# Expert weights split 2048 columns at a time, the low part in the place of the raw weights, and prompt rows combined once in two pairs

## The chip, the cores and the metric

The kernel runs on one core of a Trainium2 chip. The metric is the device time of one execution in microseconds (us). Differences below are given against the median of the kernel before, 2580.86 us.

## The reference: what is computed

One inference step of a two-layer trunk on 512 latent and 128 prompt tokens of width 1024. Each layer is a token mixer (retention in the first, latent attention in the second) followed by a mixture of 16 experts. The change is in the mixture only:

```python
affinity = jax.nn.softmax((h @ w_router).astype(jnp.float32), axis=-1)
gate, idx = lax.top_k(jnp.swapaxes(affinity, 1, 2), cap)
xe = jax.vmap(lambda hb, ib: hb[ib])(h, idx)
a = jnp.einsum('becd,edf->becf', xe, w_gate)
u = jnp.einsum('becd,edf->becf', xe, w_up)
ye = jnp.einsum('becf,efd->becd', jax.nn.silu(a) * u, w_down) * gate[..., None].astype(h.dtype)
return jax.vmap(lambda yb, ib: jnp.zeros((n, d), yb.dtype).at[ib.reshape(-1)].add(yb.reshape(-1, d)))(ye, idx)
```

Every expert takes 64 of the latent tokens and 16 of the prompt tokens (80 rows), and has three matrices of 1024 x 1024 in fp32. All results go back to their tokens and are summed there.

## The kernel before, in words

**Arithmetic.** Weights and tokens are split into a high part (rounded to `fp32r`, a format that TensorE multiplies fast) and a low part (raw minus high). A product is three `fp32r` products: high x high, low weight x high token, high weight x low token.

**Units and parts.** A weight *unit* is 128 partitions x 2048 columns (1 MB, two k-slices of a matrix). It is loaded by the SP queue into one of four raw places (`RAW_W`, `RAWS`). Half a unit, 1024 columns, is a *part*. ScalarE (ACT) copies each part into `W_HI` (`split_hi`), VectorE (DVE) writes `W_LO = RAW_W - W_HI` (`split_lo`), both in rings of six parts (`SPLITS`), and TensorE (PE) makes six matmuls of 512 columns from a part (`part`), after which it counts up the semaphore `used`. ACT may write part i only when `used` says that part i-6 is done. A raw place is loaded anew when its `lo` is done. ACT and DVE run five parts (`AHEAD`) ahead of PE.

**Turns.** Experts are taken in pairs; a *turn* works on pair p, with both `up`s (gate and up matrices, 16 parts each), and both `down`s (8 parts each), shifted so that the second expert of pair p-1 is finished within turn p. A layer has a first turn, six turns in a loop, a last turn, and a tail (the last `down`, then `combine`). In every turn but the first, between the parts of the second `up`, PE also *combines* pair p-1: the matrices `CT` of zeros and ones spread the rows `YE_HI` and `YE_LO` to tokens. There are five token tiles t (four latent, one prompt), each in two halves of 512 columns in the PSUM banks 6 and 7, and between two tiles PE does two parts of `up`. DVE adds each half to `YB2` (`accumulate`). PE waits on `c_ev` before it writes a half anew.

**Order by hand.** Each engine runs its own program in this written order, and engines meet only by semaphores. In `turn`, `split_until(n)` means: split on until `AHEAD` beyond part n. On DVE the stretch that matters is `hidden_lo`, `expert_out_lo` (the low part of the expert's output, one instruction for 64 latent rows and one for 16 prompt rows), then for each tile `split_until(down_b + 9 + 2 t)` and `accumulate(t)`. On ACT it is `hidden` (HTE_HI), `expert_out` (YE_HI, two instructions), then further splits. `down_b` is the place where the second `up` begins. Both engines wait there for PE, and PE's first `combine` comes eight parts behind it.

**Tail.** After the last `down` DVE and ACT make `YE_LO` and `YE_HI` of the last expert, PE combines five tiles with no work in between, and `update` adds the result to `X` (norm, gate), tile by tile on DVE.

## Time and profile before

| | before |
|---|---|
| time, median of 3 runs | 2580.86 us (2577.29 to 2583.99) |
| profiled execution | 2578.82 us, its span 2577.0 us |
| PE busy | 2324.0 us, 90% of the span |
| DVE, ACT busy | 1793.2 us (70%), 1304.5 us (51%) |
| mean share of the 16 DMA engines in 797 to 1400 us | 0.87, at 326 GB/s |

The span is one execution from its first to its last instruction. The mixtures lie at about 795 to 1442 us and 1920 to 2562 us. Busy times of engines overlap each other, so they don't sum to the span. PE's busy time has modelled ends (matmuls are pipelined), so its waits are read from starts. The granted clock stands as a share of TensorE's 2.4 GHz.

### The profile page before, as it was taken

To read this page: it belongs to the slowest core of one execution; us is meant where nothing else is said; L and a number is where in the kernel's file an instruction comes from. 1 tells how busy PE (TensorE), PEld (TensorE's weight loads), DVE (VectorE), ACT (ScalarE), POOL (GpSimd) and SP (SyncE) were. 2 spreads that over 40 slices of the span, in tenths; PEclk is the share of its full clock that TensorE was granted. 3 is DMA by queue.
4 is the path that set the end of the run, shared out by engine and by line. 5 is a ranking of instruction groups with operands and counts; after the bars stand their busy time and mean duration, and the time that the engine had idled before them with its cause. 6 is when DMAs were issued, how large, how long until landed. Compare 5 with 4: busy or idle time off the path is not lost.

```text
span 2577.0 us, 28840 instructions
## 1 busy us (share of the span) xinstructions
PE 2324.0 (90%) x9896; PEld 1537.3 (60%) x9896; DVE 1793.2 (70%) x2348; ACT 1304.5 (51%) x1698; POOL 336.5 (13%) x229
## 2 busy tenths in 40 slices
PE   6999999999957999999998688998859999999995
PEld 2867868678634666666665355554436666666663
DVE  3665655656657999999998512332368999999996
ACT  3222212222235877778776323332238778777773
POOL 1000000000021122112111200000221113231102
PEclk9999999999977999999999789999979999999997
DMA  7443435434236988998887210000138998888892
GB/s 250 131 123 108 148 96 164 131 115 141 90 129 221 354 319 312 348 344 330 322 314 264 87 68 0 34 1 1 63 119 316 349 350 332 333 327 315 331 343 88
DMA packets 167646, 529.04 MB, mean 205 GB/s; under 512 B 13525, under 2 KB 22282, under 8 KB 167306
## 3 DMA queue, kind: packets, MB, share of 16 engines
q1 hardware_dynamic: 162954, 515.35, 55.5%
q0 software_dynamic: 2304, 8.39, 0.9%
q10 hardware_dynamic: 2304, 4.20, 0.4%
q8 instruction: 52, 0.85, 0.1%
q14 instruction: 32, 0.26, 0.0%
HBM read 516.72 MB, written 11.17 MB: 205 GB/s over the span
## 4 chain that ended last, share of the span: by engine, by line
PE 70%; DVE 12%; issue 6%; DMA 5%; ACT 5%; POOL 1%; SPq 0%; ACTq 0%; DVEq 0%
PE ps L1511 67%; DVE W_LO L1321 6%; PE ps L1514 3%; DMA RAW_W<-in_moe_w_down_dram 3%; DMA RAW_W<-in_moe_w_gate_dram 2%; ACT YE_HI L290 1%; ACT GATE L853 1%; ACT W_HI L290 1%; DVE YE_LO L1339 1%; DVE B L1366 1%; POOL SMALL L560 1%; DVE IDX L1296 1%; DVE MIXREG L1295 0%; POOL SMALL L559 0%; DVE B L1099 0%
## 5 line engine op out<-in xcount | busy, mean ns | idle before, releaser
L1321 DVE TENSOR_TENSOR W_LO<-RAW_W,W_HI 128x1024 fp32r<-128x1024 f32 x768 | 901.4, 1220 | 81.6 <-ACT W_HI L290 75.1
L290 ACT ACTIVATE W_HI<-RAW_W 128x1024 fp32r<-128x1024 f32 x768 | 779.0, 1055 | 286.4 <-PE ps L1511 166.4
L1511 PE MATMUL ps<-W_HI,XET_HI 128*80 128x512 f32 x1024 | 331.9, 406 | 37.9 <-DVE W_LO L1321 18.6
L1511 PE MATMUL ps<-W_LO,XET_HI 128*80 128x512 f32 x1024 | 326.7, 401 | 0.0
L1511 PE MATMUL ps<-W_HI,XET_LO 128*80 128x512 f32 x1024 | 325.5, 400 | 0.0
L1511 PEld LDWEIGHTS ps<-W_HI,XET_HI 128*80 128x80 f32 x1024 | 153.2, 152 | 125.6 <-DVE W_LO L1321 26.8
L1511 PEld LDWEIGHTS ps<-W_LO,XET_HI 128*80 128x80 f32 x1024 | 155.9, 152 | 89.4 <-issue 7.7
L1511 PEld LDWEIGHTS ps<-W_HI,XET_LO 128*80 128x80 f32 x1024 | 154.8, 151 | 87.7 <-issue 6.0
L1070 DVE SCALAR_TENSOR_TENSOR ADA_SUM<-ADA_RAW,NCOL,ADA_SUM 128x512 f32<-128x512 f32 x280 | 191.3, 747 | 0.1
L1511 PE MATMUL ps<-W_HI,HTE_HI 128*80 128x512 f32 x512 | 164.7, 403 | 11.2 <-issue 11.2
L1511 PE MATMUL ps<-W_LO,HTE_HI 128*80 128x512 f32 x512 | 160.1, 394 | 0.0
L1511 PE MATMUL ps<-W_HI,HTE_LO 128*80 128x512 f32 x512 | 160.1, 394 | 0.0
L1511 PE MATMUL ps<-W,B 128*128 128x512 f32 (+1 forms) x400 | 153.6, 544 | 2.9 <-issue 1.6
L1078 DVE TENSOR_TENSOR RING_LO<-RING_RAW,RING_HI 128x1024 fp32r<-128x1024 f32 x64 | 77.5, 1222 | 78.0 <-ACT RING_HI L290 77.6
L290 ACT ACTIVATE HEADS_F<-ps 128x512 f32<-128x512 f32 (+1 forms) x52 | 32.8, 631 | 190.1 <-PE ps L1511 188.2
L622 POOL TENSOR_SCALAR CT<-STEP,MIXREG 128x512 fp32r<-128x512 f32 x16 | 25.5, 1592 | 789.4 <-PE ps L1511 789.3
L1511 PE MATMUL ps<-RING_HI,HTH 128*128 128x512 f32 x320 | 128.0, 400 | 0.0
L1511 PE MATMUL ps<-RING_HI,HTL 128*128 128x512 f32 x320 | 126.3, 395 | 0.0
L290 ACT ACTIVATE RING_HI<-RING_RAW 128x1024 fp32r<-128x1024 f32 x64 | 65.8, 1052 | 119.1 <-DMA RING_RAW<-in_ret_w_out_dram 88.5
L1511 PE MATMUL ps<-RING_LO,HTH 128*128 128x512 f32 x320 | 126.0, 394 | 0.0
L1473 DVE TENSOR_REDUCE REGION<-ps 128x1 f32<-128x640 f32 (+1 forms) x40 | 28.7, 718 | 138.0 <-PE ps L1511 138.0
L623 POOL TENSOR_SCALAR CT<-STEP,MIXREG 128x128 fp32r<-128x128 f32 x16 | 121.7, 7607 | 0.0
(218 smaller groups left out, 3584.2 us busy)
## 6 DMA issues: line engine op xcount, KB each, us to landing
RAW_W<-in_moe_w_gate_dram SPq DMA_DIRECT2D x128, 1024.0 KB, 5.3
RAW_W<-in_moe_w_up_dram SPq DMA_DIRECT2D x128, 1024.0 KB, 6.1
RAW_W<-in_moe_w_down_dram SPq DMA_DIRECT2D x128, 1024.0 KB, 7.2
ADA_RAW<-in_ada_w_dram SPq DMA_DIRECT2D x80, 512.0 KB, 3.7
RING_RAW<-in_ret_w_in_dram SPq DMA_DIRECT2D x48, 512.0 KB, 4.2
W<-in_ada_w_dram SPq DMA_DIRECT2D x4, 2048.0 KB, 14.2
RING_RAW<-in_ret_w_out_dram SPq DMA_DIRECT2D x16, 512.0 KB, 4.6
...
```

What stands on the lines that cost most here:

```text
L290: return nc.scalar.activation(out, in_, ACT.Copy, scale=scale)
L560: nc.gpsimd.tensor_tensor(out[:, t], ms[:, t], NHALF[:, t], ALU.pow).then_inc(ready, 1)
L623: nc.gpsimd.tensor_scalar(CT[:, NLAT, :], STEP1[:, 0:P], PRG[:, 0, pair:pair + 1], None, ALU.is_equal).then_inc(MS_["ct"], 1)
L853: last = nc.scalar.activation(XET[:, :, k, 0:CAP], src, ACT.Identity, scale=scale_col(layer, 1, k, 0), bias=shift_col(layer, 1, k, 0))
L1070: V_.scalar_tensor_tensor(total, w, NCOL[:, at:at + 1], total, ALU.mult, ALU.add).then_inc(ada2_mac, 1)
L1078: V_.tensor_tensor(RING_LO[:, N % RING], RING_RAW[:, N % RING], RING_HI[:, N % RING].bitcast(F32), ALU.subtract).then_inc(ring_lo, 1)
L1296: V_.max_index(IDX[0:NE, r:r + 8], best, WK[0:NE, lo:hi])
L1321: V_.tensor_tensor(W_LO[:, slot], RAW_W[:, (place + i) // 2 % RAWS, at:at + PART], W_HI[:, slot].bitcast(F32), ALU.subtract).then_inc(MS_[ ...
L1339: last = V_.scalar_tensor_tensor(v(YE_LO[to, u, :]), ps[lo:hi, 4:6, :], gates[to, 1, bass.ds(pair, 1)], v(YE_HI[to, u, :].bitcast(F32)), A ...
L1473: chain.link(V_.tensor_reduce(RMX[:, n % 2:n % 2 + 1], src, AX, ALU.max))
L1511: return T.matmul(out, lhsT, rhs, start=first, stop=last)
L1514: return T.transpose(out, in_, IDENT[0:n, 0:n])
```

## The change

There are eight places (`WSLOTS`) of 2048 columns for raw weights, and `W_LO` lies in the same memory: DVE writes the low part of a unit over the raw unit. `W_HI` has four places (`HSLOTS`) of 2048 columns. ACT and DVE split a whole unit with one instruction, three units ahead of PE. A place is loaded anew when PE has used the unit in it. A `combine` of a tile writes both banks, and DVE adds it with one instruction of 1024 columns. The prompt rows of an expert are no longer split: they are kept in plain fp32 in `YEP` (four groups of 16 rows, for the four experts of two pairs), and `combine_prompt` adds them with two plain fp32 matmuls in every second turn (`par` 0) and once in the tail. The loop now runs three times over two turns. Some small tensors move to other memory.

```diff
-RAWS, SPLITS = 4, 6
-AHEAD = SPLITS - 1
+WSLOTS, HSLOTS = 8, 4
+AHEAD = HSLOTS - 1
...
                 if not fresh:
-                    sp.wait_ge(MS_["lo"], 2 * (layer * UNITS + base + i - RAWS + 1))
+                    sp.wait_ge(MS_["used"], 2 * (layer * UNITS + base + i - WSLOTS + 1))
...
+                if fresh and not layer and i == WSLOTS - 1:
+                    sp.wait_ge(ada2_tr, NT * HEADS)
...
-                        if place + i >= SPLITS:
-                            act.wait_ge(MS_["used"], b["used"] + base + i - SPLITS + 1)
-                        at = i % 2 * PART
-                        act_copy(W_HI[:, (place + i) % SPLITS], RAW_W[:, unit % RAWS, at:at + PART]).then_inc(MS_["hi"], 1)
+                        if place + i >= HSLOTS:
+                            act.wait_ge(MS_["used"], b["used"] + 2 * (base + i - HSLOTS + 1))
+                        act_copy(W_HI[:, (place + i) % HSLOTS], RAW_W[:, slot]).then_inc(MS_["hi"], 1)
...
-                    act_copy(YE_HI[at:at + CAP, 0, :].rearrange("p (a n) -> p a n", a=2), ps[0:CAP, 4:6, :], RG[at:at + CAP, 1, bass.ds(pair, 1)])
-                    act_copy(YE_HI[at:at + CAPP, 1, :].rearrange("p (a n) -> p a n", a=2), ps[CAP:ROWS, 4:6, :],
-                             PRG[at:at + CAPP, 1, bass.ds(pair, 1)]).then_inc(MS_["y_ev"], 1)
+                    act.wait_ge(MS_["zero"], b["zero"] + 1)
+                    at, atp = 64 * odd, 64 * par + 32 * odd
+                    act_copy(YE_HI[at:at + CAP, :].rearrange("p (a n) -> p a n", a=2), ps[0:CAP, 4:6, :], RG[at:at + CAP, 1, bass.ds(pair, 1)])
+                    act_copy(YEP[atp:atp + CAPP, :].rearrange("p (a n) -> p a n", a=2), ps[CAP:ROWS, 4:6, :],
+                             PRG[atp:atp + CAPP, 1, bass.ds(quad, 1)]).then_inc(MS_["y_ev"], 1)
...
                     def split_until(done):
                         nonlocal at
-                        split_lo(base, place, at, done + AHEAD)
-                        at = done + AHEAD
+                        split_lo(base, place, at, (done + 1) // 2 + AHEAD)
+                        at = (done + 1) // 2 + AHEAD
...
-                    for lo, hi, u, gates in ((0, CAP, 0, RG), (CAP, ROWS, 1, PRG)):
-                        to = slice(at, at + hi - lo)
-                        last = V_.scalar_tensor_tensor(v(YE_LO[to, u, :]), ps[lo:hi, 4:6, :], gates[to, 1, bass.ds(pair, 1)],
-                                                       v(YE_HI[to, u, :].bitcast(F32)), ALU.mult, ALU.subtract)
-                    last.then_inc(MS_["y_lo"], 1)
+                    V_.scalar_tensor_tensor(v(YE_LO[at, :]), ps[0:CAP, 4:6, :], RG[at, 1, bass.ds(pair, 1)],
+                                            v(YE_HI[at, :].bitcast(F32)), ALU.mult, ALU.subtract).then_inc(MS_["y_lo"], 1)
...
+                def accumulate(pair, t):
+                    dve.wait_ge(MS_["c_mm"], b["c_mm"] + 4 * pair + t + 1)
+                    V_.tensor_tensor(YB2[:, t, :], ps[:, 6:8, :].rearrange("p a n -> p (a n)"), YB2[:, t, :], ALU.add).then_inc(MS_["c_ev"], 1)
...
+                def part(base, place, n, out, tokens, k):
+
+
+                    unit, at = n // 2, n % 2 * PART
+                    if n % 2 == 0:
+                        pe.wait_ge(MS_["lo"], b["lo"] + base + unit + 1)
...
+                    if t == 0:
+                        pe.wait_ge(MS_["ct"], b["ct"] + pair + 1)
+                        pe.wait_ge(MS_["y_lo"], b["y_lo"] + 2 * (pair + 1))
+                    else:
+                        pe.wait_ge(MS_["c_ev"], b["c_ev"] + 4 * pair + t)
+                    for half in range(2):
+                        for i, y in enumerate((YE_HI, YE_LO)):
+                            last = mm(ps[:, 6 + half, :], CT[:, t, :], y[:, half * HALF:(half + 1) * HALF], i == 0, i == 1)
+                    last.then_inc(MS_["c_mm"], 1)
+
+                def combine_prompt(pair, quad):
+
+                    pe.wait_ge(MS_["ctp"], b["ctp"] + quad + 1)
+                    pe.wait_ge(MS_["y_ev"], b["y_ev"] + 2 * (pair + 1))
+                    pe.wait_ge(MS_["c_ev"], b["c_ev"] + 4 * pair + 4)
+                    for half in range(2):
+                        last = mm(ps[:, 6 + half, :], CTP[:], YEP[:, half * HALF:(half + 1) * HALF], True, True)
+                    last.then_inc(MS_["cp_mm"], 1)
```

Where this shows first is DVE between the accumulates of the loop's turn. Before, two splits of 1024 columns stand between tile 0 and tile 1 (`B` is `YB2`, `ps` is PSUM):

```order
L1321 TENSOR_TENSOR W_LO<-RAW_W,W_HI 128x1024 [waits mix_hi]
L1364 ISA
L1366 TENSOR_TENSOR B<-ps,B 128x512 [waits mix_c_mm]
L1364 REGISTER_ALU
L1366 TENSOR_TENSOR B<-ps,B 128x512 [waits mix_c_mm]
L1319 REGISTER_ALU
L1321 TENSOR_TENSOR W_LO<-RAW_W,W_HI 128x1024 [waits mix_hi]
L1319 REGISTER_ALU
L1321 TENSOR_TENSOR W_LO<-RAW_W,W_HI 128x1024 [waits mix_hi]
L1364 REGISTER_ALU
L1366 TENSOR_TENSOR B<-ps,B 128x512 [waits mix_c_mm]
```

Of the changed kernel, the same place:

```order
L1326 TENSOR_TENSOR W_LO<-RAW_W,W_HI 128x2048 [waits mix_hi]
L1363 ISA
L1364 TENSOR_TENSOR B<-ps,B 128x1024 [waits mix_c_mm]
L1324 REGISTER_ALU
L1326 TENSOR_TENSOR W_LO<-RAW_W,W_HI 128x2048 [waits mix_hi]
L1363 REGISTER_ALU
L1364 TENSOR_TENSOR B<-ps,B 128x1024 [waits mix_c_mm]
```

An accumulate now stands behind one split of a whole unit, and that split waits for the whole unit's `W_HI`.

On PE, where tile 1 is combined, before (the last part ahead of it, then the tile):

```order
L1511 MATMUL ps<-W_HI,XET_LO 80x512 x2
L1821 ISA
L1511 MATMUL ps<-YE_HI,CT 128x512 [waits mix_c_ev]
L1511 MATMUL ps<-YE_LO,CT 128x512
L1821 REGISTER_ALU
L1511 MATMUL ps<-YE_HI,CT 128x512 [waits mix_c_ev]
L1511 MATMUL ps<-YE_LO,CT 128x512
```

And now:

```order
L1518 MATMUL ps<-W_HI,XET_LO 80x512 x2
L1828 ISA
L1518 MATMUL ps<-YE_HI,CT 128x512 [waits mix_c_ev]
L1518 MATMUL ps<-YE_LO,CT 128x512
L1518 MATMUL ps<-YE_HI,CT 128x512
L1518 MATMUL ps<-YE_LO,CT 128x512
```

The tile waited for half by half is now waited for once, for the accumulate of both halves.

In the tail DVE's ten halves have become four tiles and the prompt. Before:

```order
L1366 TENSOR_TENSOR B<-ps,B 128x512 [waits mix_c_mm] x10
L1124 SCALAR_TENSOR_TENSOR B<-B,SMALL,GATE 128x1024 [waits gate_ev,ru_rstd]
```

And now:

```order
L1341 SCALAR_TENSOR_TENSOR YE_LO<-ps,MIXREG,YE_HI 64x1024 [waits mix_y_ev]
L1364 TENSOR_TENSOR B<-ps,B 128x1024 [waits mix_c_mm] x4
L1368 TENSOR_TENSOR B<-ps,B 128x1024 [waits mix_cp_mm]
L1128 SCALAR_TENSOR_TENSOR B<-B,SMALL,GATE 128x1024 [waits gate_ev,ru_rstd]
```

The two halves of a tile could be written and added in turn; a whole tile takes both banks.

## Rows read from the trace of the kernel before

**Rows 1.** The page's chain of work that ended last, share by engine.

```profile
PE 70%; DVE 12%; issue 6%; DMA 5%; ACT 5%; POOL 1%; SPq 0%; ACTq 0%; DVEq 0%
```

**Rows 2.** Windows of two turns: busy us (instructions) per engine, clock, DMA, GB/s.

```profile
1052.90:1129.90 77.00, 73.76 (x333) 47.99 (x332) 72.17 (x71) 59.76 (x68) 18.24 (x5) 1.00 0.89 333
1206.80:1285.00 78.20, 75.13 (x334) 48.92 (x333) 72.58 (x72) 59.79 (x68) 11.55 (x4) 0.98 0.86 323
```

**Rows 3.** Timeline of PE from `down_b` on: start, length, operation [idle before].

```profile
1129.90 0.63 PE L1511 MATMUL ps<-W_HI,XET_HI 128*80 128x512 f32 x2
...
1136.38 0.61 PE L1511 MATMUL ps<-W_HI,XET_LO 128*80 128x512 f32 x2
1138.39 0.69 PE L1511 MATMUL ps<-W_HI,XET_HI 128*80 128x512 f32 x2 [1.39 <-DVE W_LO L1321]
...
1148.20 0.51 PE L1511 MATMUL ps<-YE_HI,CT 128*128 128x512 f32 x1 [1.72 <-DVE B L1366]
...
1152.15 0.39 PE L1511 MATMUL ps<-YE_HI,CT 128*128 128x512 f32 x1
```

**Rows 4.** Timeline of ACT at the same place.

```profile
1130.40 1.06 ACT L290 ACTIVATE W_HI<-RAW_W 128x1024 fp32r<-128x1024 f32 x1 [0.60 <-DMA RAW_W<-in_moe_w_gate_dram]
1131.37 0.75 ACT L290 ACTIVATE HTE_HI<-ps 128x320 fp32r<-128x320 f32 x2
1132.14 2.22 ACT L290 ACTIVATE YE_HI<-ps,MIXREG 64x1024 fp32r<-64x1024 f32 x2
```

**Rows 5.** Timeline of DVE at the same place.

```profile
1134.51 2.58 DVE L1339 SCALAR_TENSOR_TENSOR YE_LO<-ps,MIXREG,YE_HI 64x1024 fp32r<-64x1024 f32 x2 [0.24 <-ACT YE_HI L290]
1137.11 10.31 DVE L1321 TENSOR_TENSOR W_LO<-RAW_W,W_HI 128x1024 fp32r<-128x1024 f32 x9
1147.45 1.29 DVE L1366 TENSOR_TENSOR B<-ps,B 128x512 f32<-128x512 f32 x2
...
1152.12 2.55 DVE L1321 TENSOR_TENSOR W_LO<-RAW_W,W_HI 128x1024 fp32r<-128x1024 f32 x2
```

**Rows 6.** Waits of the whole span: total us, times, longest.

```profile
PE ps L1511 <- DVE B L1366: 21.8, 16, 1.8
...
PE ps L1511 <- DVE W_LO L1321: 18.6, 14, 2.9
```

**Rows 7.** Groups by shape (busy us, mean ns, idle before), then two timeline rows.

```profile
L1321 DVE TENSOR_TENSOR W_LO<-RAW_W,W_HI 128x1024 fp32r<-128x1024 f32 x768 | 901.4, 1220 | 81.6 <-ACT W_HI L290 75.1
L290 ACT ACTIVATE W_HI<-RAW_W 128x1024 fp32r<-128x1024 f32 x768 | 779.0, 1055 | 286.4 <-PE ps L1511 166.4 <-DMA RAW_W<-in_moe_w_gate_dram 48.7 <-DMA RAW_W<-in_moe_w_down_dram 41.8
L1359 DVE TENSOR_TENSOR MIXREG<-MIXREG,ps 80x1024 f32<-80x1024 f32 x32 | 38.8, 1212 | 2.8 <-ACT MIXREG L831 2.2
...
1126.97 0.82 DVE L1325 TENSOR_TENSOR XET_LO<-GATE,XET_HI 128x640 fp32r<-128x640 f32 x1
1123.84 0.73 ACT L290 ACTIVATE XET_HI<-GATE 128x640 fp32r<-128x640 f32 x1
```

**Rows 8.** Timeline of PE in the attention layer: plain fp32 matmuls.

```profile
1638.00 2.31 PE L1511 MATMUL ps<-W,B 128*128 128x512 f32 x5
```

**Rows 9.** Timeline of PE behind a wait of 1.73 us for DVE.

```profile
1226.77 1.05 PE L1511 MATMUL ps<-W_LO,XET_HI 128*80 128x512 f32 x2
```

**Rows 10.** Timeline of the first turn, between the two `up`s.

```profile
820.88 1.28 ACT L831 ACT_TABLE_LOAD   x1
...
824.50 0.71 PE L1511 MATMUL ps<-W_HI,XET_HI 128*80 128x512 f32 x1 [4.33 <-DVE MIXREG L1359]
```

**Rows 11.** Timeline of PE ahead of the last `down` of the first mixture.

```profile
1411.20 1.11 PE L1511 MATMUL ps<-W_HI,HTE_HI 128*80 128x512 f32 x2 [5.61 <-issue]
```

**Rows 12.** Timeline of the first mixture's tail: first combine, first and last accumulates.

```profile
1432.89 0.77 PE L1511 MATMUL ps<-YE_HI,CT 128*128 128x512 f32 x1 [5.64 <-DVE YE_LO L1339]
...
1434.12 0.69 DVE L1366 TENSOR_TENSOR B<-ps,B 128x512 f32<-128x512 f32 x1 [1.38 <-PE ps L1511]
...
1441.17 1.29 DVE L1366 TENSOR_TENSOR B<-ps,B 128x512 f32<-128x512 f32 x2 [0.23 <-PE ps L1511]
```

More of the change, by code:

```diff
@@ L124, in trunk @@
         with ExitStack() as mixture_memory:
-            RAW_W = sb("RAW_W", [P, RAWS, UNIT], mixture_memory)
-            W_HI = sb("W_HI", [P, SPLITS, PART], mixture_memory, F32R)
-            W_LO = sb("W_LO", [P, SPLITS, PART], mixture_memory, F32R)
+            RAW_W = sb("RAW_W", [P, WSLOTS, UNIT], mixture_memory)
+            sb("BEFORE_ROUTE", [P, 12672], mixture_memory)
+            ROUTE = sb("ROUTE", [P, 2, TOK], mixture_memory)
+        with ExitStack() as mixture_memory:
+            W_LO = sb("W_LO", [P, WSLOTS, UNIT], mixture_memory, F32R)
+            W_HI = sb("W_HI", [P, HSLOTS, UNIT], mixture_memory, F32R)
             XET_HI = sb("XET_HI", [P, 2, KD, ROWS], mixture_memory, F32R)
@@ L479, in mix_turn @@
                 for i, unit in enumerate(turn_units(p, first)):
-                    if first and i == RAWS:
+                    if first and i == WSLOTS:
                         store_rows(layer)
-                    mix_load(layer, base, place, i, unit, first and i < RAWS)
+                    mix_load(layer, base, place, i, unit, first and i < WSLOTS)
             def mix_all(layer):
@@ L876, in mix_act, with turn @@
                 split_tokens(0, 1, None)
-                def turn(p, first, last):
-                    base, place = first_part(p, first)
+                def turn(p, par, quad, first, last):
+                    base, place = first_unit(p, first)
                     up_a, down_b, up_b, down_a = turn_parts(first)
@@ L910, in mix_act @@
-                with act.Fori(1, PAIRS - 1) as p:
-                    turn(p, False, False)
-                turn(PAIRS - 1, False, True)
-                split_hi(*first_part(PAIRS, False), AHEAD, 2 * DOWN)
+                    hidden(2 * p + 1, 2 * base + down_a)
+                    expert_out(p, quad, 0, par, 2 * base + down_a)
+                turn(0, 0, 0, True, False)
+                with act.Fori(0, PAIRS // 2 - 1) as q:
+                    turn(2 * q + 1, 1, q, False, False)
+                    turn(2 * q + 2, 0, q + 1, False, False)
@@ L1394, in turn @@
                         expert_out_lo(p - 1, 1)
-                        for t in range(NT):
+                        for t in range(NLAT):
                             split_until(min(down_b + 9 + 2 * t, up_b))
-                            accumulate(p - 1, (t,))
+                            accumulate(p - 1, t)
+                        if not par:
+                            accumulate_prompt(quad - 1)
                     split_until(up_b)
@@ L1783, in gather, with up, down @@
                     last.then_inc(MS_["xg_tr"], 1)
[L1785 to L1790 removed]
+                def part(base, place, n, out, tokens, k):
+                    unit, at = n // 2, n % 2 * PART
+                    if n % 2 == 0:
+                        pe.wait_ge(MS_["lo"], b["lo"] + base + unit + 1)
+                    halves = W_HI[:, (place + unit) % HSLOTS, at:at + PART], W_LO[:, (place + unit) % WSLOTS, at:at + PART]
+                    for i, (x, w) in enumerate(((0, 0), (0, 1), (1, 0))):
                         for half in range(2):
[L1792 removed]
+                            last = mm(ps[0:ROWS, out + half, :], tokens[x][:, k, :], halves[w][:, half * HALF:(half + 1) * HALF],
                                       k == 0 and i == 0, k == KD - 1 and i == 2)
                     last.then_inc(MS_["used"], 1)
[L1796 removed]
+                def up(base, place, n, par, lo, hi):
                     tokens = (XET_HI[:, par], XET_LO[:, par])
                     for i in range(lo, hi):
[L1800 to L1802 removed]
+                        part(base, place, n + i, 2 * (i // 2 % 2), tokens, i // 4 * 2 + i % 2)
+                def down(base, place, n, lo, hi):
                     for i in range(lo, hi):
[L1804 removed]
+                        part(base, place, n + i, 4, (HTE_HI[:], HTE_LO[:]), i)
                 def hidden_tr(e):
@@ L1832, in mix_pe, with turn @@
                 pe.wait_ge(MS_["xp_ev"], b["xp_ev"] + 2)
-                def turn(p, first, last):
-                    base, place = first_part(p, first)
+                def turn(p, par, quad, first, last):
+                    base, place = first_unit(p, first)
                     up_a, down_b, up_b, down_a = turn_parts(first)
@@ L1850, in turn @@
                         pe.wait_ge(MS_["y_lo"], b["y_lo"] + 2 * p - 1)
-                        down(base + up_a, place + up_a, 0, 4)
+                        down(base, place, up_a, 0, 4)
                         if not last:
```

198 lines of the change are left out of this document (93 added, 105 removed).

## Prediction, made before the changed kernel was run

> **What bounds the kernel now.** I read the chain of waits first: PE holds 70% of it, DVE 12%, ACT and DMA 5% each [rows 1]. So PE's own work is the bound, and what another engine does counts only where PE waits for it. The windows of two turns say the same of the mixture: in 77.0 us PE is busy 73.8, DVE 72.2, ACT 59.8, and the DMA engines 0.89 of the time [rows 2]. DVE is almost as full as PE, and nothing has much slack.
>
> Then the timeline of one turn, counted from D, the moment at which PE starts the second `up` (1129.90). Thirty matmuls, five parts, take it to 1136.84, so a part is 1.388 us and a matmul 0.23 [rows 3]. PE waits twice: 1.39 us for `W_LO` at D + 8.5, and 1.72 us for an accumulate, ahead of tile 1, at D + 18.3 [rows 3]. Both have one source. At D, ACT should turn to HTE_HI and YE_HI, but it has waited 0.60 us for a weight transfer and still splits, so HTE_HI starts at D + 1.47 and YE_HI ends at D + 4.46 [rows 4]. DVE makes YE_LO until D + 7.2, then nine splits until D + 17.5, and only then the accumulate that tile 1 waits for [rows 5]. The table of waits has 21.8 us for DVE's accumulates and 18.6 us for `W_LO` [rows 6]: nearly all are these two places in the 14 turns that combine. Ends of pipelined matmuls hide about 0.16 us of each wait, so in starts the 28 waits are 40.4 + 4.5 = 45 us, 3.2 a turn.
>
> **Costs of the new instructions.** None of 2048 columns is in the trace. `W_LO` takes 1.22 us for 1024 columns, DVE's like subtraction 0.82 for 640 [rows 7]: 1.04 ns a column and 0.15 fixed, so 2.29 us for 2048. Nine in a row take 10.31, 1.146 each [rows 5], so in a row 2.2. Bounds: 2.13 (nothing fixed) and 2.44 (twice the old). `W_HI`: 1.055 and 0.73 us [rows 7] give 1.92; bounds 1.75 and 2.1. An accumulate of 1024 columns out of PSUM is like DVE's 80x1024 product, 1.21 [rows 7], against 1.29 for two halves [rows 5]. I take 2.2, 1.92, 1.21.
>
> **The turn afterwards.** *Transfers.* A place is now refilled when PE is done with it, eight units ahead; ACT wants the unit four units later, 11.1 us of PE's time. Four transfers can be under way where about three could be. I cost the refill at nothing: PE's work covers it, at 0.89 DMA share. If that cover were gone ACT would be 1.3 us late at D as now.
>
> *First wait.* ACT on time: HTE_HI at D + 0.2 (a hand-over is 0.24 [rows 5]), YE_HI done 2.99 us later [rows 4], D + 3.2. YE_LO is one instruction instead of two, half of 2.58 [rows 5]: D + 3.4 to 4.7. But the next unit's `W_HI` starts only behind YE_HI: ready at D + 5.1. Then, by the order of instructions, five splits stand ahead of the first accumulate, ten parts where there were nine: 5 x 2.2 = 11.0, D + 16.2, accumulate to D + 17.4. The wait for `W_LO` goes (unit 3 is needed at D + 8.3 and ready at 7.4). PE reaches tile 1 at 8 parts, tile 0 (4 x 0.23) and 2 parts: D + 14.8. It waits **2.6 us**, and what was two waits is one. Whatever is won on YE_LO is lost to the tenth part that now is split ahead of the accumulate.
>
> *A second wait, new.* The accumulate of tile 2 stands behind the split of a unit whose `W_HI` may be written only when PE has used the unit four places back. That unit is used up exactly when PE comes to tile 2. From there: hand-over 0.2, `W_HI` 1.92, `W_LO` 2.29, accumulate 1.21, hand-overs 0.1: 5.7 us. PE comes to tile 3 after one tile and two parts, 0.92 + 2.78 = 3.7. It waits **2.0 us**. With parts the same loop was 0.2 + 1.06 + 1.22 + 0.69 = 3.2, inside the 3.7, and PE shows no wait there (tile 2 follows tile 1 by 3.95, [rows 3]). The same loop bounds tile 1 as well (at D + 16.8), so the first wait can't fall under 2.0. Ahead of tile 2 there is none, since the first wait gave DVE the time, and none ahead of the prompt for the like reason. What is queued behind DVE's late accumulates is the next `hidden`, wanted 5 us later.
>
> Waits: 14 x 4.6 = 64 against 45: **+19.5**. Bounds: +11 (both at 2.0) and +38 (ACT late by 1.3 as now).
>
> **PE's own work.** A turn loses the prompt tile, 4 x 0.23 = 0.92, and every second turn but the first gets two plain fp32 matmuls. Five take 2.31 us [rows 8], at most 0.46 each. 14 x 0.92 less 6 x 0.92: **-7.4**.
>
> **The clock.** After the wait of 1.73 us in another turn PE's pairs of matmuls take 1.05 us, not 0.62 [rows 9]: the granted clock had dropped to the lower level, 1.2 GHz, for a while. Such a turn shows a clock of 0.98 and is 1.2 us longer than one with 1.00 [rows 2]; eight of the 14 turns show 0.98. Waits of 2.6 and 2.0 us will have it more often, I say 16 times in place of eight, at 1.2 us: **+10**. Bounds: 0 (eight, as now) and +24 (after each of the 28 waits).
>
> **First and last turns.** Between the two `up`s of the first turn PE waits 4.33 us [rows 10]: silu needs both banks, and ACT loads its table (1.28 [rows 10]). ACT was also late there; hand-over, table, silu (1.0) and DVE's product (1.21) still make 3.7. I take -0.5 in each layer, **-1**. Ahead of the last `down` PE waits 5.61 us [rows 11], in which one of the two YE_LO instructions goes: **-2.5** in both.
>
> **The tail.** Before, the halves overlap: from 1432.89 to 1442.46 (1441.17 + 1.29), the end of the last accumulate, 9.6 us [rows 12]. Now a tile is serial: its first two matmuls alone take 1.23 us to the accumulate [rows 12], two more 0.86 at the lower clock, accumulate 1.21: 3.3; at the full clock 2.6. Two of each and the prompt (2.4) make 14.2. It starts 1.3 earlier (one YE_LO). Nothing covers it, DVE's `update` is behind it: +3.5 in each layer, **+7**.
>
> **The sum.** 19.5 - 7.4 + 10 - 1 - 2.5 + 7 = +25.6. Against the profiled execution, 2578.82 (its span is 2577.0, 1.8 us lie around it): 2604.4. The runs' median is 2.0 above that execution, so 2606.4; I say **2606**, 1.0% slower. This case's own range is 2584 to 2632.
>
> **Rivals.** *Wide instructions pay off, both waits vanish.* DVE loses 24 x 0.1 us on splits, 2.6 on YE_LO and about 1 on accumulates, 6 us of its 72 a turn. The Trainium skill says so: by "VectorE: DVE Perf Modes", section "The TRN2 errata — SBUF-src ops pay a fixed extra latency per instruction", one large tile pays a fixed cost once and many small ones pay it each. By that rule the trace agrees with 0.15 us a split, and the change is a gain. As a mechanism here: if DVE's rate alone set the waits, 6 us less would empty them, -45, the clock would stay up, -10, and with -7.4, -3.5 and +7 it makes 2522 in terms of the median. Against it: the waits are set by the loop PE, ACT, DVE, PE over whole units, which rate doesn't shorten; it decides if five splits and the loop take under 3.7 + the lead, that is if ACT gets `W_HI` ahead without waiting for `used`. Chance 0.12.
>
> *Only the new wait is missing.* If tile 3 isn't reached by PE before DVE (loop under 3.7 us), one wait of 2.6 stays: 14 x 2.6 = 36, -9, clock as before, -7.4 - 3.5 + 7: 2568. It needs DVE and ACT to take under 2.1 us together for a unit, below both lower bounds. Chance 0.12; split between faster and no change.
>
> *No difference that can be told.* The clock falls no more often and the first wait is at its floor: +11 - 7.4 - 3.5 + 7 = +7, 2588. Chance 0.08.
>
> *The forecast.* 0.68.
>
> **How the numbers follow.** What this kernel's measurement can tell from no change is about 0.3%, 7.7 us, so slower begins at 2588.6. Of the forecast's 0.68 some 0.04 lie below. Slower 0.66, same 0.15 (0.04, 0.08 and a part of the second rival), faster 0.19. The range 2578 to 2630 leaves out the first rival, the second, and a little on either end of the forecast's.
>
> **What would show it.** Right: in a combining turn no wait for `W_LO` at D + 8.5; PE idle about 2.6 us ahead of tile 1 and about 2.0 ahead of tile 3, both released by DVE's accumulate; ACT's `W_HI` ahead of tile 3 released by PE, not by a transfer; ACT's waits for `RAW_W` transfers mostly gone; turns of 78 to 80 us; 0.98 and below as the clock in most; a tail of some 14 us. Wrong: a turn under 77 us, ACT still late at D (then up to 2630), or PE's 0.23 us a matmul changed, which I have no reason for.

## The result, and the profile after

The changed kernel takes 2610.8 us (median of four runs, 2604.7 to 2615.8) where the kernel before takes 2582.4 (median of four, 2577.3 to 2587.0; three of them are those behind the 2580.86 of the prediction). The ratio is 1.0117, with a 95% interval of 1.009 to 1.0144: 1.2% slower. The forecast was 2606.

The profiled execution after is the slowest of its four runs (2615.8), the one before lay 3.6 us under its median. So the two profiles differ by 36.9 us, the medians by 28.4.

First the page of the kernel after: busy time by engine, and the chain of work that ended last.

```profile
PE 2334.1 (89%) x9864; PEld 1540.0 (59%) x9864; DVE 1710.0 (65%) x1848; ACT 1253.8 (48%) x1314; POOL 195.3 (7%) x219
...
PE 78%; DVE 10%; issue 5%; ACT 5%; POOL 1%; DMA 0%; ACTq 0%; SPq 0%; DVEq 0%
```

DMA had 5% of the chain [rows 1] and has none now: eight places for raw weights do what they should. DVE keeps 10%, though the change took work from it. The windows of two like turns (from D to D, the moment at which PE starts the second `up`) say how full the engines are; the columns are those of [rows 2].

```profile
1053.16:1133.24 80.08, 75.64 (x329) 49.03 (x328) 66.42 (x39) 56.71 (x44) 6.35 (x4) 0.96 0.88 323
1213.38:1290.28 76.90, 72.45 (x329) 47.39 (x328) 66.44 (x39) 56.69 (x44) 5.15 (x3) 1.00 0.90 327
```

DVE was busy 72.2 of 77.0 us and is busy 66.4 of 76.9 to 80.1. A turn got no shorter for it. The first of these two turns has two stretches at the lower clock and the second has none, which is why they differ by 3.2 us. The timelines of one turn tell why. D is 1133.24 here. PE, from D on:

```profile
1133.24 0.64 PE L1518 MATMUL ps<-W_HI,XET_HI 128*80 128x512 f32 x2
...
1144.30 0.40 PE L1518 MATMUL ps<-YE_HI,CT 128*128 128x512 f32 x1
...
1150.81 0.79 PE L1518 MATMUL ps<-YE_HI,CT 128*128 128x512 f32 x1 [2.63 <-DVE B L1364]
...
1152.68 1.05 PE L1518 MATMUL ps<-W_HI,XET_HI 128*80 128x512 f32 x2
...
1156.15 0.40 PE L1518 MATMUL ps<-YE_HI,CT 128*128 128x512 f32 x1
...
1161.78 0.50 PE L1518 MATMUL ps<-YE_HI,CT 128*128 128x512 f32 x1 [1.82 <-DVE B L1364]
...
1165.55 1.88 PE L1518 MATMUL ps<-YEP,CTP 128*128 128x512 f32 x4
1166.86 1.03 PE L1518 MATMUL ps<-W_HI,HTE_HI 128*80 128x512 f32 x2
```

PE no longer waits for `W_LO` at D + 8.5. It waits 2.63 us ahead of tile 1 (D + 17.57) and 1.82 us ahead of tile 3, both times for DVE's accumulate. The prompt product shows as four records, not two. DVE and ACT at the same place:

```profile
1136.69 1.28 DVE L1341 SCALAR_TENSOR_TENSOR YE_LO<-ps,MIXREG,YE_HI 64x1024 fp32r<-64x1024 f32 x1 [0.93 <-ACT YEP L294]
1138.52 11.10 DVE L1326 TENSOR_TENSOR W_LO<-RAW_W,W_HI 128x2048 fp32r<-128x2048 f32 x5 [0.55 <-ACT W_HI L294]
1149.54 1.22 DVE L1364 TENSOR_TENSOR B<-ps,B 128x1024 f32<-128x1024 f32 x1
1150.67 2.28 DVE L1326 TENSOR_TENSOR W_LO<-RAW_W,W_HI 128x2048 fp32r<-128x2048 f32 x1
1152.92 1.23 DVE L1364 TENSOR_TENSOR B<-ps,B 128x1024 f32<-128x1024 f32 x1
1158.30 2.29 DVE L1326 TENSOR_TENSOR W_LO<-RAW_W,W_HI 128x2048 fp32r<-128x2048 f32 x1 [4.16 <-ACT W_HI L294]
1160.51 1.22 DVE L1364 TENSOR_TENSOR B<-ps,B 128x1024 f32<-128x1024 f32 x1
```

```profile
1144.50 1.92 ACT L294 ACTIVATE W_HI<-RAW_W 128x2048 fp32r<-128x2048 f32 x1 [0.61 <-PE ps L1518]
1148.21 1.91 ACT L294 ACTIVATE W_HI<-RAW_W 128x2048 fp32r<-128x2048 f32 x1 [1.79 <-PE ps L1518]
1156.35 1.92 ACT L294 ACTIVATE W_HI<-RAW_W 128x2048 fp32r<-128x2048 f32 x1 [6.23 <-PE ps L1518]
```

Ahead of tile 1 DVE is plainly busy: five wide splits from D + 5.3 to D + 16.4, then the accumulate. The fifth of them needs the `W_HI` that ACT could begin only at 1144.50, when PE had left its place, but DVE came to it a little later still, so here DVE's queue and not the place is the bound. Ahead of tile 3 it is the other way round. DVE is idle for 4.16 us, since ACT is; and ACT is idle for 6.23 us because PE still uses the place for `W_HI` until 1156.15. Then `W_HI`, `W_LO` and accumulate follow one another until 1161.73, while PE, which freed the place, has only 3.7 us of work before it wants the result. That is the loop of the prediction, 5.6 us long in the trace.

Where the 36.9 us lie, stretch by stretch of the two profiles, worked out from starts of PE's and DVE's instructions (D1 and D7 are the first and the last D of a layer):

| stretch | first mixture | second mixture |
|---|---|---|
| up to D1 | -3.2 | -1.2 |
| D1 to D7, six turns | +10.1 | +14.5 |
| D7 to the last matmul of the last `down` | -1.5 | -0.9 |
| from there to the first update | +7.4 | +7.1 |
| attention between the mixtures | +4.6 | |

The attention stretch is no work of the change: over all kernels of this study it took 477.3 to 483.7 us, and the same code came out at 482.5 and 478.3. It is chance. (0.3 us of the first row is the start of the program.)

### The profile page after: what moved, and what is told of

The parts are those of the page before. It is cut to its first block, busy times and chain, and to the rows that moved or that the text cites. A ratio compares the mean times of both kernels' runs of the same rounds, so it can differ in the third digit from the quotient of the medians.

```text
span 2613.9 us, 26756 instructions
## 1 busy us (share of the span) xinstructions
PE 2334.1 (89%) x9864; PEld 1540.0 (59%) x9864; DVE 1710.0 (65%) x1848; ACT 1253.8 (48%) x1314; POOL 195.3 (7%) x219
## 4 chain that ended last, share of the span: by engine, by line
PE 78%; DVE 10%; issue 5%; ACT 5%; POOL 1%; DMA 0%; ACTq 0%; SPq 0%; DVEq 0%
PE ps L1518 74%; DVE W_LO L1326 4%; PE ps L1521 3%; ACT W_HI L294 2%; DVE B L1364 2%; ACT YE_HI L294 1%; ACT YEP L294 1%; DVE IDX L1300 1%; POOL SMALL L561 1%; POOL SMALL L560 0%; DVE MIXREG L1299 0%; DVE B L1103 0%; DVE ROUTE L1301 0%; DVE B L1128 0%; DVE X L1129 0%
## 5 line engine op out<-in xcount | busy, mean ns | idle before, releaser
L1326 DVE TENSOR_TENSOR W_LO<-RAW_W,W_HI 128x2048 fp32r<-128x2048 f32 x384 | 868.5, 2290 | 146.1 <-ACT W_HI L294 142.8
L294 ACT ACTIVATE W_HI<-RAW_W 128x2048 fp32r<-128x2048 f32 x384 | 724.4, 1915 | 256.1 <-PE ps L1518 255.5
L1518 PE MATMUL ps<-YE_HI,CT 128*128 128x512 f32 x128 | 61.8, 483 | 78.7 <-DVE B L1364 70.0
L1518 PEld LDWEIGHTS ps<-W,B 128*128 128x128 f32 x400 | 74.2, 193 | 77.8 <-issue 77.1
## 6 DMA issues: line engine op xcount, KB each, us to landing
W<-in_ada_w_dram SPq DMA_DIRECT2D x4, 2048.0 KB, 14.1
```

What stands on the lines that cost most here:

```text
L294: return nc.scalar.activation(out, in_, ACT.Copy, scale=scale)
L1326: V_.tensor_tensor(W_LO[:, slot], RAW_W[:, slot], W_HI[:, (place + i) % HSLOTS].bitcast(F32), ALU.subtract).then_inc(MS_["lo"], 1)
L1518: return T.matmul(out, lhsT, rhs, start=first, stop=last)
```

## The experiments

To compare them I use three numbers besides the time. *Waits* are all gaps between starts of neighbouring matmuls of over 0.6 us, less the usual 0.23, from D to the `down` behind it, summed over the 14 combining turns. *Low clock* is how many stretches there show matmuls 0.43 us apart in place of 0.23, and what that adds. *Tail* is from the last `down` matmul of the first mixture to the first update. All are from the one profiled execution. A median is set against that of the kernel before, measured beside it; those medians were 2579.9 us for e1 to e4, 2581.7 for e5 to e8 and 2583.7 for e9 and e10.

| kernel | median us | ratio to before (95%) | waits us | low clock | tail us |
|---|---|---|---|---|---|
| before | 2582.4 | 1 | 44.1 | 8, 11.3 us | 16.4 |
| after | 2610.8 | 1.0117 (1.009 to 1.0144) | 66.8 | 14, 18.6 us | 23.7 |
| e1, after again | 2610.7 | 1.0115 (1.0101 to 1.013) | 66.8 | 12, 15.7 us | 23.8 |
| e2, after, accumulates earlier | 2531.0 | 0.981 (0.9798 to 0.9823) | 8.4 | 0 | 24.0 |
| e3, before, accumulates earlier | 2554.9 | 0.9893 (0.9877 to 0.9909) | 25.4 | 4, 5.5 us | 16.5 |
| e4, after, six slots | 2594.1 | 1.0046 (1.0027 to 1.0065) | 48.0 | 13, 18.4 us | 23.9 |
| e5, after, half-size splits | 2544.4 | 0.9846 (0.9822 to 0.9869) | 20.7 | 0 | 23.6 |
| e6, after, prompt in one pass | 2604.0 | 1.008 (1.0059 to 1.0101) | 66.9 | 15, 19.6 us | 21.4 |
| e7, after, combine by halves | 2582.5 | 1.0 (0.9988 to 1.0013) | 52.6 | 9, 12.6 us | 16.5 |
| e8, best, wide splits | 2507.5 | 0.9704 (0.9681 to 0.9728) | 0 | 0 | 12.2 |
| e9, e5 and e2 together | 2524.3 | 0.9777 (0.9755 to 0.9799) | 0 | 0 | 24.2 |
| e10, e8 with half-size splits | 2505.6 | 0.97 (0.9677 to 0.9723) | 0 | 0 | 12.2 |

Theory: the slowdown is two waits for DVE's accumulates, one made by the order of DVE's instructions with five wide splits ahead of the first accumulate, one by the loop of whole units through PE, ACT, DVE and back. Its rivals: DVE has too little room whatever its order is; or the in-place low part, the wide accumulate or the prompt product is what costs.

**e1: the changed kernel again.**

> The changed kernel once more, nothing edited. If the slowdown is its own, it lies again 1.009 to 1.0145 times above the kernel before, some 2605 to 2612 us. In its profile the latent attention between the two mixtures, whose code did not change, took 366.9 us against 361.5 us before: if that is chance from run to run, it comes out anywhere from 360 to 367 here, while each combining turn has again a wait of about 2.8 us ahead of tile 1 and 2.0 us ahead of tile 3.

Measured 2610.7 us, ratio 1.0115. The attention stretch (all of it, of which the expectation's 366.9 us are a part) was 482.5 us again here, but 478.3 in e2, whose code there is the same. The slowdown repeats.

**e2: the accumulates one split earlier.**

```diff
                         for t in range(NLAT):
-                            split_until(min(down_b + 9 + 2 * t, up_b))
+                            split_until(min(down_b + 7 + 2 * t, up_b))
                             accumulate(p - 1, t)
```

> The changed kernel with one number changed in VectorE's order: the accumulates of a combining turn stand one unit split earlier (four splits ahead of accumulate 0, not five). Theory of the order: the wait ahead of tile 1 is one wide split (2.29 us) and an accumulate too long. VectorE then ends accumulate 0 about 15.1 us after TensorE starts the second `up`, as TensorE ends the weights behind tile 0 at about 14.9; the wait ahead of tile 1 falls from 2.8 to 0 to 0.3 us, and since each later accumulate too comes one split earlier, the one ahead of tile 3 falls from 2.0 to under 0.5. 14 turns x about 4.4 = 62 us off, and up to 14 low-clock stretches of 1.2 us with it: 2530 to 2552 us, below both kernels. Rival (VectorE has too little room in the turn, whatever its order): the wait moves to a W_LO that TensorE waits for, and the time stays within 10 us of the changed kernel's 2605 to 2612.

Measured 2531.0 us: 80 us off for one number. DVE and PE in its turn with D at 1112.53:

```profile
1117.80 8.90 DVE L1326 TENSOR_TENSOR W_LO<-RAW_W,W_HI 128x2048 fp32r<-128x2048 f32 x4 [0.55 <-ACT W_HI L294]
1126.62 1.22 DVE L1364 TENSOR_TENSOR B<-ps,B 128x1024 f32<-128x1024 f32 x1
1127.75 2.28 DVE L1326 TENSOR_TENSOR W_LO<-RAW_W,W_HI 128x2048 fp32r<-128x2048 f32 x1
1129.95 1.22 DVE L1364 TENSOR_TENSOR B<-ps,B 128x1024 f32<-128x1024 f32 x1
```

```profile
1127.89 0.50 PE L1518 MATMUL ps<-YE_HI,CT 128*128 128x512 f32 x1 [0.43 <-DVE B L1364]
...
1131.71 0.39 PE L1518 MATMUL ps<-YE_HI,CT 128*128 128x512 f32 x1
...
1135.38 0.40 PE L1518 MATMUL ps<-YE_HI,CT 128*128 128x512 f32 x1
```

Four splits, then the accumulate at D + 14.1. The wait ahead of tile 1 is 0.43 us of idle time (0.62 from starts) and the one ahead of tile 3 has gone. The turns take 72.7 and 74.4 us at a clock of 1.00:

```profile
1039.86:1112.53 72.67, 72.22 (x330) 47.51 (x328) 66.22 (x39) 56.72 (x44) 5.55 (x4) 1.00 0.95 354
```

The waits fell by 58 us and the low clock by 19, together 77 of the 80. The rival of too little room is out. The second wait went without a change to the loop itself. The `W_LO` that closes the loop no longer stands ahead of the accumulate of the tile behind it but one tile later, so PE is not asked to wait for its own release. The same holds for tile 1, whose fifth split was of that kind too. The prediction's floor of 2.0 us for the first wait stands only while that split is ahead of the accumulate.

**e3: the same number in the kernel before.**

> The kernel before with the same number changed in VectorE's order, nothing else: one unit (two of its half-size splits) fewer ahead of accumulate 0. Its waits in the combining turns were 45 us in 14 turns (1.4 us ahead of a tile behind an accumulate, 1.3 us for a W_LO). Theory of the order: the first kind goes, the W_LO kind stays or grows by some tenths, since one split fewer is in hand there: 2560 to 2578 us, 5 to 22 us below the kernel before. Rival: W_LO waits take up all of it, 2580 to 2600 us.

Measured 2554.9 us, 25 off and below the range that I gave. In its table of waits PE's for DVE's accumulate has fallen from 21.8 us to 0.6, and the one for `W_LO` is longer than the 18.6 us of [rows 6]:

```profile
PE ps L1511 <- DVE W_LO L1321: 24.2, 15, 2.8
```

Waits fell by 18.7 us and low clock by 5.8, the latter being what I had left out. So the place of the accumulate was wrong in the kernel before already. In the changed kernel it costs three times as much, 80 us against 25, since a second wait hangs on it there.

**e4: six slots for raw and low parts, six for high parts.**

```diff
-WSLOTS, HSLOTS = 8, 4
-AHEAD = HSLOTS - 1
+WSLOTS, HSLOTS = 6, 6
+AHEAD = 3
```

(with the memory, the counts of landed loads and the wait of the first loads that hang on it)

> The changed kernel with its 96 KB per partition divided otherwise: six slots for raw weights and low parts and six for high parts (eight and four in the change), the splits in the same order and three units ahead as in the change. ScalarE's W_HI then does not wait for TensorE to leave the unit four back. Theory: the wait ahead of tile 1 is VectorE's order alone and stays 2.8 us; the wait ahead of tile 3 is the loop of TensorE's last use, W_HI, W_LO and accumulate, 5.7 us in a turn of the loop against TensorE's 3.7, and it goes or falls under 0.4 us: 14 x 1.6 to 2.0 = 22 to 28 us off, 2578 to 2590 us. Rival (the wait ahead of tile 3 is VectorE's own pace): no change, within 5 us of 2605 to 2612; a second rival: raw weights come too late with six slots, and the time grows.

Measured 2594.1 us, 17 off and not the 22 to 28 that I expected. The wait ahead of tile 3 has gone in all 14 turns, as the loop says it should: `W_HI` no longer waits for PE. But the one ahead of tile 1 is 2.7 to 4.4 us now, and ACT shows why:

```profile
1132.87 1.92 ACT L294 ACTIVATE W_HI<-RAW_W 128x2048 fp32r<-128x2048 f32 x1 [0.16 <-DMA RAW_W<-in_moe_w_gate_dram]
1135.42 1.92 ACT L294 ACTIVATE W_HI<-RAW_W 128x2048 fp32r<-128x2048 f32 x1 [0.64 <-DMA RAW_W<-in_moe_w_up_dram]
1137.98 1.92 ACT L294 ACTIVATE W_HI<-RAW_W 128x2048 fp32r<-128x2048 f32 x1 [0.64 <-DMA RAW_W<-in_moe_w_gate_dram]
```

The splits now follow the transfers, one unit in 2.56 us, instead of DVE's 2.2. That is the second rival, in part: six slots make the raw weights late, and the longer first wait takes back part of what the second gave. Both waits of the theory are told apart by this kernel, but it is no way to a faster one.

**e5: half-size splits, the rest of the change kept.**

```diff
-                        act_copy(W_HI[:, (place + i) % HSLOTS], RAW_W[:, slot]).then_inc(MS_["hi"], 1)
+                        act_copy(W_HI[:, unit % HSLOTS, at], RAW_W[:, slot, at]).then_inc(MS_["hi"], 1)
...
-                        V_.tensor_tensor(W_LO[:, slot], RAW_W[:, slot], W_HI[:, (place + i) % HSLOTS].bitcast(F32), ALU.subtract).then_inc(MS_["lo"], 1)
+                        V_.tensor_tensor(W_LO[:, slot, at], RAW_W[:, slot, at], W_HI[:, unit % HSLOTS, at].bitcast(F32), ALU.subtract).then_inc(MS_["lo"], 1)
```

(with `AHEAD = 5`, counted in parts, and the semaphores counted by part that hang on it: so nine parts stand ahead of the first accumulate, where the change has ten)

> The changed kernel with its unit splits cut in two again: W_HI and W_LO 1,024 columns at a time, five half-size splits ahead and in the place in the turn that the kernel before gave them (nine ahead of accumulate 0), while everything else of the change stays (low part over the raw weights, prompt rows once in two pairs, accumulates of 1,024 columns). Theory (the two waits are the grain and the place of the splits, nothing else of the change): nine half-size splits at 1.2 us after the YE_LO at 4.75 us end at some 15.4, accumulate 0 at 16.6, so the wait ahead of tile 1 is about 2.0 us, not 2.8, and the loop of last use, W_HI, W_LO and accumulate is 1.06 + 1.2 + 1.2 = 3.5 us against TensorE's 3.7, so the wait ahead of tile 3 goes: 14 x 2.2 to 2.8 = 31 to 39 us off the changed kernel's 2611, 2570 to 2582 us. Rival (the in-place low part or the wide accumulate itself is what costs): within 8 us of 2611.

Measured 2544.4 us, 66 off where I expected 31 to 39. DVE in its turn with D at 1115.71, and under it PE with the wait that is left:

```profile
1119.17 1.28 DVE L1343 SCALAR_TENSOR_TENSOR YE_LO<-ps,MIXREG,YE_HI 64x1024 fp32r<-64x1024 f32 x1 [1.81 <-ACT YEP L294]
1120.48 10.31 DVE L1328 TENSOR_TENSOR W_LO<-RAW_W,W_HI 128x1024 fp32r<-128x1024 f32 x9
1130.71 1.22 DVE L1366 TENSOR_TENSOR B<-ps,B 128x1024 f32<-128x1024 f32 x1
```

```profile
1131.98 0.50 PE L1520 MATMUL ps<-YE_HI,CT 128*128 128x512 f32 x1 [1.34 <-DVE B L1366]
```

The ninth split ends at D + 15.1, not 15.4, since the first starts right behind YE_LO: a half-size `W_HI` is there at once. So the wait ahead of tile 1 is 1.34 us of idle time (1.5 from starts), not 2.0, the one ahead of tile 3 is gone, and that is 46 us. What I had not counted is the clock: no turn shows a low stretch any more, another 19 us. The theory holds. All of the change but the width of the splits is worth 37 us (2544.4 against 2581.7 for the kernel before), and the width, with the tenth part that it puts ahead of the accumulate, costs 66. This run does not tell these two apart. With the order mended, e2 against e9 below, the width by itself costs nothing that can be told.

**e6: the prompt product in one pass.**

```diff
-            CTP = sb("CTP", [P, P], mixture_memory)
+            CTP = sb("CTP", [P, P], mixture_memory, F32R)
...
-            YEP = sb("YEP", [P, D], mixture_memory)
+            YEP = sb("YEP", [P, D], mixture_memory, F32R)
```

> The changed kernel with the prompt's placement matrix and rows (CTP, YEP) held in the rounded fp32 form that the other products use, so that each prompt product is one pass instead of plain fp32; the prompt rows' weighted outputs are then rounded once and carry no low part. In the trace a plain product of 512 columns shows as two records, four records of 0.43 us in a combine_prompt, not the two that the prediction counted. Theory: a combine_prompt falls from 1.7 us to about 0.5; six stand in the turns and two in the tails, there at half clock: 6 x 1.2 + 2 x 2.4 = 12 us off, 2597 to 2601 us. Rival (the plain product ran in the shadow of the next wait, W_LO or the hidden transposes): under 4 us off.

Measured 2604.0 us, 7 off: more than the rival's 4, less than the 10 to 14 that I expected. The groups by shape, of the kernel after and of e6:

```profile
L1518 PE MATMUL ps<-YEP,CTP 128*128 128x512 f32 x32 | 18.8, 718 | 2.8 <-DVE B L1364 2.8
```

```profile
L1518 PE MATMUL ps<-YEP,CTP 128*128 128x512 f32 x16 | 6.2, 471 | 2.8 <-DVE B L1364 2.8
```

Half the records, a third of the busy time. 12.6 us of PE's work went and 7 us of time: 15 low-clock stretches, against 14 and 12 in the two profiles of the changed kernel, can explain 1 to 4 us of the rest, and I did not test that. From span to span it is 14.4 us less than e1, 5.0 of which are chance in the attention stretch.

**e7: combine and accumulate by halves, as before the change.**

```diff
-                    V_.tensor_tensor(YB2[:, t, :], ps[:, 6:8, :].rearrange("p a n -> p (a n)"), YB2[:, t, :], ALU.add).then_inc(MS_["c_ev"], 1)
+                    for half in range(2):
+                        dve.wait_ge(MS_["c_mm"], b["c_mm"] + 8 * pair + 2 * t + half + 1)
+                        dst = YB2[:, t, half * HALF:(half + 1) * HALF]
+                        V_.tensor_tensor(dst, ps[:, 6 + half, :], dst, ALU.add).then_inc(MS_["c_ev"], 1)
```

(on PE `combine` waits and signals for each half to match)

> The changed kernel with combine and accumulate by halves of 512 columns again, as in the kernel before (a semaphore for each half, the next tile's first half released by the first half accumulated); prompt rows as in the change. Theory: the first half is free one 0.69 us accumulate after the split ahead of it, not 1.22, but two halves take 1.37 instead of 1.22: the wait ahead of tile 1 falls by 0.5 us, the one ahead of tile 3 rises or falls by 0.3, and in the tail tiles follow each other about 0.8 us sooner: 14 x 0.3 to 0.7 + 2 x 3 = 10 to 16 us off, 2595 to 2601 us. Rival (wide accumulate is the better one, since it is shorter in sum): 0 to 8 us more than 2611.

Measured 2582.5 us, 28 off, the time of the kernel before. Twice what I expected, for two reasons. Both waits of a turn fell by 0.5 us (2.10 and 1.26 in PE's timeline, 15 us in sum) and 5 low-clock stretches with them (6 us). And the tail fell by 7.3 us in each layer. These add up to more than the 28: the stretches from D to `down` got only 16 us shorter and not 21, since small gaps between the halves came in. The tail of the kernel after, PE's rows from the second tile on:

```profile
1439.95 0.79 PE L1518 MATMUL ps<-YE_HI,CT 128*128 128x512 f32 x1 [1.32 <-DVE B L1364]
...
1443.34 0.80 PE L1518 MATMUL ps<-YE_HI,CT 128*128 128x512 f32 x1 [1.32 <-DVE B L1364]
...
1446.73 0.80 PE L1518 MATMUL ps<-YE_HI,CT 128*128 128x512 f32 x1 [1.32 <-DVE B L1364]
...
1450.21 3.75 PE L1518 MATMUL ps<-YEP,CTP 128*128 128x512 f32 x4 [1.41 <-DVE B L1364]
```

The first tile took 2.94 us (it begins at 1437.01), the next three 3.39, 3.39 and 3.48, since PE and DVE take turns on one pair of banks. The granted clock fell to its lower level within the first tile and stayed there (0.50 from 1438.5 on); the prompt product alone is 3.75. In e7 the same rows:

```profile
1430.70 0.80 PE L1520 MATMUL ps<-YE_HI,CT 128*128 128x512 f32 x1
...
1432.70 0.50 PE L1520 MATMUL ps<-YE_HI,CT 128*128 128x512 f32 x1
...
1436.52 1.96 PE L1520 MATMUL ps<-YEP,CTP 128*128 128x512 f32 x4 [0.88 <-DVE B L1366]
```

PE works on one half while DVE empties the other, the clock comes back at the third tile (0.58 for the second, 1.00 from 1432.7 on), and the prompt product takes 1.96.

**e8: what the experiments point to.** e2 and e7 together, and another tail:

```diff
+                gates_out = (gate_ev, 4 * (2 * layer + 2))
+                combine_prompt(PAIRS - 1, PAIRS // 2 - 1, 0, gates_out)
+                free = (gates_out, (MS_["cp_ev"], b["cp_ev"] + PAIRS // 2), gates_out, (MS_["c_ev"], b["c_ev"] + 8 * (PAIRS - 1) + 2))
                 for t in range(NLAT):
-                    combine(PAIRS - 1, t)
-                combine_prompt(PAIRS - 1, PAIRS // 2 - 1)
+                    combine(PAIRS - 1, t, (6, 0, 2, 6)[t], free[t])
```

(DVE accumulates in the same order and from the same banks)

> The changed kernel with the accumulates one unit split earlier (2531 us by itself), combine and accumulate by halves, and another tail: after the last `down` the plain fp32 prompt product is issued first, into PSUM banks 0 and 1, while VectorE makes the last YE_LO, and the four latent tiles go to banks 6, 0, 2 and 6, so that only one of them waits for an accumulate. Theory: the wait left ahead of tile 1 falls from 0.6 us to about 0.1 (14 x 0.5 = 7 us), and the tail from 18 us (first combine to the first update) to about 10 to 12 (2 x 6 to 8 = 12 to 16 us): 2508 to 2516 us. Rival for the tail (VectorE's five accumulates set it, not TensorE's waits): 2 x 3 us off, 2518 to 2524 us.

Measured 2507.5 us, half a microsecond under the range: 3.0% below the kernel before and 4.0% below the changed one. No wait of over 0.6 us is left in the combining turns. The tail, PE:

```profile
1393.17 1.96 PE L1522 MATMUL ps<-YEP,CTP 128*128 128x512 f32 x4 [2.98 <-ACT YEP L294]
1394.57 0.79 PE L1522 MATMUL ps<-YE_HI,CT 128*128 128x512 f32 x1
...
1396.45 0.50 PE L1522 MATMUL ps<-YE_HI,CT 128*128 128x512 f32 x1 [0.40 <-DVE B L1372]
...
1399.11 0.39 PE L1522 MATMUL ps<-YE_LO,CT 128*128 128x512 f32 x1
```

and DVE:

```profile
1395.17 1.23 DVE L1372 TENSOR_TENSOR B<-ps,B 128x1024 f32<-128x1024 f32 x1 [0.78 <-PE ps L1522]
1396.31 4.87 DVE L1368 TENSOR_TENSOR B<-ps,B 128x512 f32<-128x512 f32 x8
1401.09 1.27 DVE L1128 SCALAR_TENSOR_TENSOR B<-B,SMALL,GATE 128x1024 f32<-128x1024 f32 x1
```

The prompt product lies in the time in which PE waited for YE_LO, and PE has done all four tiles 4.9 us after the first began. DVE's accumulates are the bound there now (4.87 us for the eight halves, until 1401.2). From the last `down` to the update it is 12.2 us instead of 23.7.

**e9 and e10: is the wide split worth anything once nothing waits for it?** e9 is e5 with e2's number, e10 is e8 with e5's splits.

> The changed kernel with half-size splits (alone: 2544 us) and with the accumulates one unit split earlier (alone: 2531 us): seven half-size splits ahead of accumulate 0. It tells what the wide split itself is worth once no wait hangs on it. Theory A (VectorE is off the critical path as soon as the order is right, so 28 us less of its busy time buy nothing): accumulate 0 is ready as soon as tile 0 is, the wait ahead of tile 1 goes but for about 0.3 us, no low-clock stretches, 2524 to 2533 us, the same as with wide splits within 0.3 per cent. Rival (wide splits pay by themselves): 2538 us or more.

> The fastest version so far (2507 us: wide splits, accumulates one unit earlier, combine and accumulate by halves, prompt product first in the tail, tail tiles in other PSUM banks) with half-size splits instead of wide ones. Same question on the other base: theory A 2503 to 2511 us, no difference to be told; rival 2514 us or more. If half-size splits are the better ones here, what is left ahead of tile 1 and the wait for the last split of each part show it, and it comes below 2503.

Measured 2524.3 us (e2 with wide splits: 2531.0) and 2505.6 us (e8 with wide splits: 2507.5). The intervals of the second pair lie on each other, those of the first touch. Half-size splits cost DVE 19 us more, and no time that shows. The group of e9:

```profile
L1328 DVE TENSOR_TENSOR W_LO<-RAW_W,W_HI 128x1024 fp32r<-128x1024 f32 x768 | 887.7, 1216 | 23.2 <-ACT W_HI L294 22.6
```

against the row of the kernel after:

```profile
L1326 DVE TENSOR_TENSOR W_LO<-RAW_W,W_HI 128x2048 fp32r<-128x2048 f32 x384 | 868.5, 2290 | 146.1 <-ACT W_HI L294 142.8
```

If anything they are better: e9 has none of the 8.4 us of waits that e2 has left.

## Why the prediction was right, and where its terms were off

**The mechanism held.** No wait for `W_LO` at D + 8.5; one wait of 2.6 us ahead of tile 1 and a new one ahead of tile 3, for the reasons given; ACT's idle time released by PE and none of it by `RAW_W` transfers; turns of 76.9 to 80.1 us. Two of the twelve turns took 76.9 us, which is under the 77 that the prediction named as a sign of being wrong: both waits are in them too, but the clock never fell. The durations of the new instructions, 2.20 in a row, 1.92 and 1.21 us, were measured as 2.20 (five in 11.10, with the last one's end), 1.92 and 1.22. e4 and e5 take the loop away and the wait ahead of tile 3 goes with it; e2 takes the blocking split from ahead of the accumulates, and of both waits only 0.4 us are left.

**The terms.** Forecast against what the profiles show:

| term | forecast | measured |
|---|---|---|
| waits in the 14 turns | +19.5 | +22.7 (66.8 - 44.1) |
| PE's own work | -7.4 | -2.7 |
| clock in the turns | +10 | +7.3 (18.6 - 11.3) |
| first turns | -1 | -4.1 |
| wait ahead of the last `down` | -2.5 | -2.6 |
| tail | +7 | +14.5 |
| other small gaps | 0 | -2.5 |
| sum | +25.6 | +32.6 |

The wait ahead of the last `down` fell from 6.00 to 4.70 us between starts in each layer. The sum is the 36.9 us between the two profiles without the 4.6 us of the attention stretch and the -0.3 of the program's start. The small gaps are what is left of it after the other rows.

*PE's own work* was mis-sized at the plain fp32 product. I took the five matmuls of [rows 8] as whole products of 0.46 us. A product of 512 columns in plain fp32 is two records of 0.43 us, so the prompt product of the change is 1.7 us, not 0.92: -14 x 0.92 + 6 x 1.7 = -2.7. e6 shows it, with half the records in one pass.

*The tail* was mis-sized too: 18.1 us from the first combine to the first update, and not 14.2. I had two of the four tiles at full clock and the prompt at 2.4 us with its accumulate. The four tiles took 13.2 us in place of 11.8, the last three of them wholly at the lower clock, and the prompt 3.8 to its accumulate and 4.9 with it. Of its 2.5 us too many 0.7 are the two records a product again (at full clock, in e7, it takes 3.1 with its accumulate), the rest is the clock. The step that failed here is the clock's: I let it come back, and a PE that works 2.1 us and then idles 1.3, again and again, never got it back here. e7, with overlap, did.

*The clock* came out near its term by two errors that cancel: 14 low stretches and not 16, and the turn with two of them is 3.2 us longer than the like turn with none (80.08 and 76.90), 1.6 each and not 1.2. (The 18.6 us count only the matmuls 0.43 us apart. In six of the stretches the first gap behind the wait is longer as well, 0.59 in place of 0.34.)

*The first turns* gained more than the 0.5 us in each layer, 2.9 and 1.2. In the first one the wait of 4.33 us between the `up`s [rows 10] fell to 2.88, where ACT had waited for transfers before; the rest I have not followed up.

The errors are +3.2, +4.7, -2.7, -3.1, -0.1, +7.5 and -2.5, together +7.0. That they partly cancel is luck, and so is part of the 5 us between forecast and time: the medians lie 8.5 us closer together than the two profiles do.

**The rivals.** *Wide instructions pay off, both waits vanish* (2522) was wrong for this kernel, and e2 shows what it was missing: with the accumulates one split earlier both waits go but for 0.4 us and the time is 2531. But it is not the width that pays, since e9 gets 2524 with half-size splits. The rule of the Trainium skill, "VectorE: DVE Perf Modes", section "The TRN2 errata — SBUF-src ops pay a fixed extra latency per instruction", agrees with the trace in busy time (1216 ns for 1024 columns, 2290 for 2048) and says nothing of where a wait ends. *Only the new wait is missing* did not come true either; e4 makes it so by another division of memory, and loses part of it to the transfers. *No difference that can be told* is excluded by the interval, and by e1's.

What stays open: how the 37 us that the rest of the change is worth divide between the low part over the raw weights and the prompt rows in two pairs. No run takes them apart. The waits point to the eight raw places: before, ACT waited 115.9 us for raw weights ahead of its splits and PE 18.6 us for `W_LO`; in the changed kernel and in e5 both are gone.
